# Order of the work at the end of a first projection, and two masks side by side in their buffer

## The edit

On VectorE, the last three scalings move from the fifth to the sixth step of the last pair, which puts them behind the combine of that step, and three of the last six low halves move ahead of the last combine. On ScalarE, the last three high halves of x move from the fifth to the sixth step, behind the high half of the second projection's second weight piece. The masks of the first two blocks lie at columns 0 and 256 of their buffer instead of both at column 0, VectorE no longer waits for the first one's store before it writes the second, and the placement no longer holds the two apart.

```diff
@@ -420,7 +420,7 @@
         if kind == "VT":
             return done[("VS", step[1])][1]
         if kind == "CHUNKS":
-            return last("CHUNKS") + 3
+            return 0.0
         return 0.0
 
     def round_time(step):
@@ -588,6 +588,10 @@
         LOADS.setdefault(max(SLOT_OF[_s] - AHEAD, _at, spilled_at(_s), SLOTS * NP), []).append(_s)
 
 
+def chunk_column(b):
+    return 256 * b
+
+
 def last_rounds(step):
     return step[2] + 1 >= (ROUNDS_S if step[1] == "s" else ROUNDS)
 
@@ -1080,7 +1084,8 @@
                     m = MASKS.index(b)
                     w, r = (KEYS_S, 8 * P) if b == "s" else (P * (b + 1), P * b)
                     sp.wait_ge(sem_mask, m + 1)
-                    sp.dma_start(z_mask[r:r + P, 0:w], msk_new[:, 0:w]).then_inc(sem_mask_out, 16)
+                    at = chunk_column(b) if kind == "CHUNKS" else 0
+                    sp.dma_start(z_mask[r:r + P, 0:w], msk_new[:, at:at + w]).then_inc(sem_mask_out, 16)
                 elif kind == "ZZ":
                     _, b, kv = step
                     c = block_column(b)
@@ -1896,8 +1901,8 @@
                         squares(10 + 4 * (p - 1) + i - 3)
                     if (p, i) == (3, 3):
                         root("B")
-                    if p == NPAIR - 1 and i in (1, 2, 4, 5):
-                        for k in {1: range(5), 2: range(5, 10), 4: range(10, 13), 5: range(13, KT)}[i]:
+                    if p == NPAIR - 1 and i in (1, 2, 4, 6):
+                        for k in {1: range(5), 2: range(5, 10), 4: range(10, 13), 6: range(13, KT)}[i]:
                             xb_high(k)
 
             for slot in range(SLOTS * NP, TAIL + SLOTS):
@@ -2273,9 +2278,9 @@
 
                     w = P * (step[1] + 1)
                     dve.wait_ge(sem_gemm, OPS_A)
-                    dve.wait_ge(sem_mask_out, 16 * MASKS.index(step[1]))
-                    link(nc.vector.memset(msk_new[:, 0:w], 0.0))
-                    link(nc.vector.memset(msk_new[0:64, w - 64:w], NEG_MASK))
+                    at = chunk_column(step[1])
+                    link(nc.vector.memset(msk_new[:, at:at + w], 0.0))
+                    link(nc.vector.memset(msk_new[0:64, at + w - 64:at + w], NEG_MASK))
                     dve.sem_inc(sem_mask, 1)
                 elif kind == "QS":
                     dve.wait_ge(sem_qs_hi, 1)
@@ -2506,14 +2511,16 @@
                         roots_out("B")
                     if p in (NPAIR - 3, NPAIR - 2) and 1 <= i <= 5:
                         xb_scale(5 * (p - NPAIR + 3) + i - 1)
-                    if p == NPAIR - 1 and i in (3, 5):
-                        for k in {3: range(10, 13), 5: range(13, KT)}[i]:
+                    if p == NPAIR - 1 and i in (3, 6):
+                        for k in {3: range(10, 13), 6: range(13, KT)}[i]:
                             xb_scale(k)
                     if p == NPAIR - 1 and i in (1, 2):
                         for k in {1: range(5), 2: range(5, 10)}[i]:
                             xb_low(k)
+            for k in range(10, 13):
+                xb_low(k)
             combine(NPAIR - 1, 7)
-            for k in range(10, KT):
+            for k in range(13, KT):
                 xb_low(k)
             dve.wait_ge(sem_cmb, 8 * NPAIR)
             finish(NPAIR - 1)
```

## The computation

```python
h = _rmsnorm(x, g_pre)
z = jnp.einsum('btd,de->bte', h, w_in)          # 1024 prompt tokens and 8 x 16 stream tokens
q, k, v, ga, qi, ki, wi, bg, cg, hc, gb = jnp.split(z, _offsets(), axis=-1)
...
iscore = jnp.where(admissible[None], iscore, -jnp.inf)   # key chunk <= query chunk, chunks of 64
_, sel = lax.top_k(iscore, topk)                         # 256 keys per query
...
z = jnp.concatenate([attn * jax.nn.silu(ga), conv * jax.nn.silu(gb)], axis=-1)
return x + _rmsnorm(jnp.einsum('bte,ed->btd', z, w_out), g_post)
```

## The kernel as it stood

| what | before |
|---|---|
| median of 3 runs | 2145.89 us (2143.87 to 2147.12) |
| the profiled execution | 2144.75 us, span 2142.8 us |
| TensorE busy | 2097.8 us (98%) |
| VectorE, ScalarE, GpSimd busy | 1563.6, 851.0, 461.9 us |
| granted TensorE clock, 793 to 800, 800 to 810, 810 to 820 us | 1.00, 0.83, 1.00 |
| 18 matmuls of the second projection, at 830.50 us | 4.20 us |
| one low half of a weight piece on GpSimd, at 787.47 us | 2.40 us |
| combines of VectorE ahead of the last scalings, at 786.74 us | 2.08 us, 5 of them |

### Profiler output for the unedited kernel

One profiled execution on the slowest core, in us unless ns is written; L12 is line 12 of the kernel. 1 busy time (PEld: TensorE's weight loads), 2 busy tenths in 40 slices (PEclk: granted clock), 3 DMA queues, 4 the chain that ended last, 5 costly groups with the idle time before them and its releaser, 6 DMA issues.

```text
span 2142.8 us, 29703 instructions
## 1 busy us (share of the span) xinstructions
PE 2097.8 (98%) x11317; PEld 1839.6 (86%) x11317; DVE 1563.6 (73%) x2350; ACT 851.0 (40%) x1224; POOL 461.9 (22%) x201
## 2 busy tenths in 40 slices
PE   6999999999999999999999999999999999999998
PEld 6899999999999988788887787788887887888886
DVE  8887778888888886989587886899896544152105
ACT  8543333333333454333454344443323544242222
POOL 0000000000000023333332333333343322343331
PEclk9999999999999999999999999999999999999999
DMA  7443332222232446444455452422233433367344
GB/s 257 156 150 109 111 126 85 85 87 94 92 109 85 159 158 144 138 143 133 133 150 179 146 170 83 136 88 99 93 117 127 157 103 123 104 204 268 135 169 167
DMA packets 169836, 287.76 MB, mean 134 GB/s; under 512 B 43616, under 2 KB 97888, under 8 KB 169568
## 3 DMA queue, kind: packets, MB, share of 16 engines
q1 hardware_dynamic: 169696, 285.86, 40.7%
HBM read 244.25 MB, written 41.56 MB: 133 GB/s over the span
## 4 chain that ended last, share of the span: by engine, by line
PE 83%; DVE 13%; issue 1%; ACT 1%; DMA 1%; POOL 0%; SPq 0%; DVEq 0%; ACTq 0%
PE ps L1300 32%; PE ps L1367 23%; PE ps L1405 19%; PE ps L1426 5%; DVE isc L2265 3%; DVE top L2264 3%; PE ps L1475 2%; PE ps L1273 2%; DVE w_lo L1936 1%; PE ps L1543 1%; DVE conv L2138 0%; DVE F L2336 0%; PE ps L1522 0%; ACT w_hi L1579 0%; DVE F L2313 0%
## 5 line engine op out<-in xcount | busy, mean ns | idle before, releaser
L1252 POOL TENSOR_TENSOR w_lo<-w_raw,w_hi 128x1024 fp32r<-128x1024 f32 x186 | 459.3, 2470 | 1638.2 <-ACT w_hi L1579 1638.2
L1300 PE MATMUL ps<-xop,w_hi 128*128 128x320 f32 x3424 | 758.5, 311 | 25.4 <-DVE w_lo L1936 17.4
L1367 PE MATMUL ps<-act_parts,w_hi 128*128 128x512 f32 x1952 | 620.4, 399 | 2.9 <-POOL w_lo L1252 1.8
L1579 ACT ACTIVATE w_hi<-w_raw 128x1024 fp32r<-128x1024 f32 x346 | 366.1, 1059 | 601.9 <-PE ps L1405 196.2
L1300 PEld LDWEIGHTS ps<-xop,w_hi 128*128 128x128 f32 x3424 | 576.0, 189 | 27.4 <-DVE w_lo L1936 22.2
L1300 PE MATMUL ps<-xop,w_lo 128*128 128x320 f32 x1712 | 530.9, 310 | 0.0
L1367 PEld LDWEIGHTS ps<-act_parts,w_hi 128*128 128x128 f32 x1952 | 362.3, 188 | 85.3 <-POOL w_lo L1252 3.0
L1367 PE MATMUL ps<-act_parts,w_lo 128*128 128x512 f32 x976 | 385.3, 395 | 0.0
L1405 PE MATMUL ps<-w_hi,act_parts 128*128 128x512 f32 x1024 | 336.5, 397 | 1.9 <-ACT nat L1745 1.9
L1300 PEld LDWEIGHTS ps<-xop,w_lo 128*128 128x128 f32 x1712 | 323.6, 189 | 0.0
L1405 PEld LDWEIGHTS ps<-w_hi,act_parts 128*128 128x128 f32 x1024 | 192.7, 188 | 48.9 <-issue 2.6
(11 more groups left out here) (205 smaller groups left out, 1961.2 us busy)
## 6 DMA issues: line engine op xcount, KB each, us to landing
w_raw<-in_w_in SPq DMA_DIRECT2D x244, 512.0 KB, 4.5
w_raw<-in_w_out SPq DMA_DIRECT2D x72, 512.0 KB, 4.8
conv<-in_x_prompt SPq DMA_DIRECT2D x17, 512.0 KB, 5.7
conv<-z_mix SPq DMA_DIRECT2D x28, 256.0 KB, 3.6
qraw<-z_qi SPq DMA_DIRECT2D x24, 256.0 KB, 4.3
x<-in_x_a SPq DMA_DIRECT2D x8, 640.0 KB, 9.5
fin_x<-in_x_prompt SPq DMA_DIRECT2D x10, 512.0 KB, 8.1
qraw<-z_q SPq DMA_DIRECT2D x16, 256.0 KB, 3.0
```

What stands on the lines that cost most here:

```text
L1252: nc.gpsimd.tensor_tensor(w_lo[:, r], weight_source(h), w_hi[:, r].bitcast(F32), ALU.subtract).then_inc(sem_w_lo, 1)
L1300: last = nc.tensor.matmul(ps[:, bank, 0:HALF_A], wt[:, o % RING, k], xop[:, u, part, k], start=(start and k == 0 and wt is w_hi and part = ...
L1367: last = nc.tensor.matmul(ps[:, bank, 0:T_B], wt[:, r, k % 8], a[:, k], start=(k == 0 and wt is w_hi and a is act_hi), stop=(k == KT - 1 a ...
L1579: return nc.scalar.activation(out, in_, ACT.Copy)
```

## On the chip

Run time stayed within half a per cent, up by 0.23%.

| what | before | after |
|---|---|---|
| median | 2146.48 us (17 runs, 2142.51 to 2153.72) | 2152.34 us (17 runs, 2151.05 to 2154.97) |
| ratio to before, 95% interval | | 1.0023 [1.0015, 1.0031] |
| the profiled execution | 2144.75 us, span 2142.8 us | 2151.34 us, span 2149.2 us |
| TensorE busy | 2097.8 us | 2099.7 us |
| TensorE's stops behind 780 us, added up from its timeline | 8.99 us | 13.42 us |

The kernel became slower by 0.23%. Both stops at the seam that the forecast spoke of the earlier trace rows are gone: the page after has no idle time ahead of the second projection's matmuls (last column: idle before, releaser).

The account below looks back on a forecast made before the run. The prediction saw TensorE held at the seam by VectorE's and ScalarE's order: 1.11 + 1.83 + 1.82 = 4.8 us to gain, nothing for the masks, less half a microsecond, giving 2141.6 us (range 2137.5 to 2146.0).

Parts of the forecast that it names:

- Both stops at the seam: Between first and second projection: TensorE's idle 1.11 us before the second's first tile and 1.83 us before its second half.
- a slow stretch of 1.82 us: Behind the 1.83 us stop: 36 matmuls in 10.22 us, where the later pace would give 8.40.
- the price of the masks' half: Masks side by side remove VectorE's 6.32 us wait; side work moves about two slots earlier; nothing counted for it.
- half a microsecond: Behind the seam: amount taken off the gain for new small waits, as TensorE waits little from there on.
- The way to a slower kernel: Earlier side work reaches TensorE before keys and queries are split, beside fewer free buffers; about 2151 us; slower: chance 0.08.
- the forecast's third term: Behind the seam's second stop: 1.82 us of slow matmuls to be gained, the granted clock being lowest (0.83) there.

## Looking back

### Why the prediction was wrong

**What was right: the seam.** The forecast was that moving additions and the second weight piece ahead of the last scalings takes away two stops of TensorE (1.11 and 1.83 us) and a slow stretch of 1.82 us, 4.8 us in all. Both stops are gone. A side step is a piece of the index scores, the selection or the attention; the placement puts it into a slot, six matmuls of the second projection that take 1.40 us. With the new order and the masks side by side, but every side step left in the slot it had before, the kernel took 2141.45 us against 2144.74, ratio 0.9980 [0.9971, 0.9989]: 0.20%, some 4.3 us (2.4 to 6.2 by the interval; the medians are 3.3 us apart). The way is shown, the size less surely. The slow stretch is not in every run: in one with the old order a stop of 1.81 us at the same place had none behind it. And of the 3.7 us between the spans of the two traces 1.1 lie ahead of the seam, where both kernels do the same, and 2.6 behind it.

**Which step failed: the price of the masks' half.** The forecast counted nothing for the wait of VectorE that the second mask's own place takes away, saw that side work then starts about two slots earlier, and took off half a microsecond, because TensorE waits little in that part. That TensorE waited little with the old placement says nothing of the new one. Dropping the gap between the masks moved 306 of 555 side steps, by up to eight slots. Against the kernel with the new order and the old placement, the whole change is at 1.0023 / 0.9980 = 1.0043, about 9 us. **This re-placement of the side work is the main cause of the slower kernel.** Put into the old kernel by itself, with the masks side by side and without the new order at the seam, it made it slower too: 2150.76 us against 2144.74, ratio 1.0025 [1.0015, 1.0035].

**Where the 9 us are.** The traces of the whole change and of the new order with the old placement, whose spans are 2149.2 and 2139.1 us, tell it. The first index head (scores of queries against keys, for the selection) waits 3.57 us for its operands, with 1.78 us lost in slow matmuls behind it; with the old placement it waits 0.32, and no stretch there is slow. A score in the attention of the first query block, 440 us later, waits 3.27 us, with 1.54 us of slow matmuls. That is 3.25 + 1.78 + 3.27 + 1.54 = 9.8 us. The spans are 10.1 us apart, of which 0.6 lie ahead of the seam; all other stops together are 0.6 us shorter. With the side steps from about 1220 us on put back into their old slots the kernel took 2147.15 us against 2144.74, ratio 1.0006; with those up to there put back instead, 2146.38 against 2146.48, ratio 0.9993. So the early part costs 0.26% (1.0006 against 0.9980), and the late part 0.13% (0.9993 against 0.9980) or 0.17% (1.0023 against 1.0006). The intervals of these runs are 0.2% wide, so the order of the two is less sure than their sum.

**The first stop comes of two halves meeting.** TensorE reaches the first head sooner (no stops at the seam, and a placement two slots earlier). VectorE, although it no longer waits 6.32 us for a mask's store, has the head's queries ready at 806.63 us, as at 806.64 before: beside GpSimd's two low halves three scalings took 4.77 us instead of 3.02, its last multiplications came 3.04 us later, and the keys' low half took 2.43 us instead of 0.69. The new placement with the old order has no stop there; the new order with the old placement has one of 0.32 us.

**The second stop comes of steps put ahead of work that was due.** The split of some keys into high and low halves moved by one slot, from behind a weight piece and the convolution's taps to ahead of them. Its data came too late for that place: the buffer was free only after a store, and from that store's issue to the copy of the keys are 8.94 us, where the placement counts 4.5 from the end of that step. ScalarE and VectorE stood at it for 8.32 and 3.67 us with due work behind them. Then the taps met two low halves of GpSimd and took 5.56 us instead of 1.54, VectorE read the first score late, and TensorE stood before the third, which needs that score's bank. With this step and the split of the queries beside it put back by one slot the stop fell from 3.27 to 1.47 us; by that trace the rest stayed because the values and scores, too, were nearer to the keys, which no run tested. That run's time (2149.73 us against 2144.74, ratio 1.0020 [1.0010, 1.0029]) does not set it apart from the whole change.

**The way to a slower kernel was named and underrated.** The forecast put the case in which side work reaches TensorE before its keys are split at about 2151 us, and gave slower by over 0.2% a chance of 0.08. The measured 2152.34 us is close to that case: two stops of over three microseconds, where it spoke of several of two, with operands not ready at the first and a bank not free at the second. The rows that could have warned of it were there: in the trace before, VectorE ended the first queries' low half at 806.64 and TensorE's first head came at 811.95, 5.3 us later. The seam (4.8 us) and two slots (2.8 us) take 7.6 us out of that, so it holds only if VectorE comes sooner, and the forecast did not ask whether it does.

### What to carry to other kernels

A placement computed from a model of times is part of the program: a change that relaxes one constraint in it shifts everything behind, and is to be judged by where each engine, which goes through its work in order, will stand and wait for data, not by the wait that it takes away. Change order and placement apart from each other and time each: here a gain of 0.20% lay under a loss of 0.43%. When a stop of the busiest engine is taken away, ask what it meets next, since that work was timed for the later arrival.

### What the runs showed of the hardware

VectorE and GpSimd hold each other up. VectorE operations on two SBUF operands beside a GpSimd low half (2.40 us alone) end about half a microsecond after it: the keys' low half ends at 805.37, GpSimd's at 804.82. Two of the convolution's taps take 5.56 us beside two low halves, and 1.54 alone. Combines (VectorE's sums of products) with one operand in PSUM are not lengthened: six in a row took 2.46 us, and those behind GpSimd's start at 786.90 came 0.40 us apart, as the first two ahead of it. The Trainium skill's page "SBUF — State Buffer", section "SBUF: two separate sides", says that the two engines share a port pair that is locked for a whole instruction, against a VectorE operation with two SBUF inputs too; the trace agrees, with 2.43 against 0.69 us for the same operation where GpSimd had started 0.48 us ahead of it.

The slow stretch behind a stop of about 1.8 us is not a fixed price. In the profiled run of before, 36 matmuls behind the 1.83 us stop took 10.22 us and the granted clock was 0.83 over 800 to 810 (0.50 from 801 to 804); with the new placement and the old order the same stop, 1.81 us, was followed by 30 matmuls in 7.28 us and a clock of 1.00. Behind a stop of over 3 us it varied too: at the first head of the whole change the granted clock was 0.50, so 1.2 GHz instead of 2.4, from 807.1 to 810.0 us, and 1.78 us were lost; with the side steps from about 1220 us on put back the same head waited as long (3.53 us), the granted clock stayed at 1.00, four matmuls took 0.93 us instead of 0.70 and six behind them the usual 1.40. A stop of 1.88 or 1.89 us that all seven traces have at the same place of the work, between 1808 and 1819 us, shows it best: over the 4 us behind it the granted clock was 1.00 in four of them and 0.57 or 0.58 in three. So the forecast's third term, 1.82 us, was one run's and no constant.
